# Eight of the 22 up-projection column pairs as a 2x2 block product with seven products

## The edit

Eight columns of the FFN (5, 7, ... 19, called paired) compute gate and up together. Their 1024 x 256 weights are taken as 2x2 blocks (upper and lower rows, up and gate columns), the activations as 2x2 blocks too (token halves, upper and lower features), and the 2x2 product is made with seven block products of 12 matmuls each (84) in place of eight (2 tiles, 96 matmuls). The sums that it needs are made on VectorE: sums of activation blocks once ("blend", with "blend_lo", in columns 0 to 3), sums of weight blocks for each paired column ("sums"), and the sums of the products in a buffer in SBUF ("pair_out", on ScalarE for products 1, 5, 6, 4 and on VectorE for 2, 3, 7). The low parts of the paired weights and of their sums are three splits ("pair_split": parts 0 and 1 of 1024 columns, part 2 of 1536). The down projection now goes in five groups (4, 4, 4, 4, 6 columns); two down tiles of the group before are done beside each column of the next one. The conv's prompt and sample rows are joined into one row of 560 columns, so each tap is one instruction and not two; the high part of the gated product moves from VectorE to ScalarE. Several semaphores are merged. In the diff's middle parts, the first of each pair of functions is ScalarE's, the second VectorE's.

```diff
...
-FFN_GROUPS = [range(0, 8), range(8, 15), range(15, 22)]
...
+FFN_GROUPS = [range(0, 4), range(4, 8), range(8, 12), range(12, 16), range(16, 22)]
+PAIRED = list(range(5, 20, 2))
...
+def make_ffn_order():
+
+    order = []
+    for g, group in enumerate(FFN_GROUPS):
+        for j, i in enumerate(group):
+            beside = [(f"down{g - 1}", "add", n) for n in (2 * j, 2 * j + 1)] if g and j < 4 else []
+            if i in PAIRED:
+                q = PAIRED.index(i)
+                order += [("prod", q, r) for r in (1, 2, 5, 6)] + beside[:1]
+                order += [("prod", q, r) for r in (3, 7)] + beside[1:] + [("prod", q, 4)]
+            else:
+                order += [("up", "gate", i), ("up", "up", i)] + beside
+    return order + [(LAST_DOWN, "add", n) for n in range(KT)]
...
+    def split_next(n):
+        return [("w_hi", n + 2)] if n + 2 < len(TILES) else [], [("w_lo", n + 2)] if n + 2 < len(TILES) else []
+
+    s.append(("pair_load", 0))
+    at = 0
+    for j, (phase, kind, n) in enumerate(FFN_ORDER):
+        if phase == LAST_DOWN:
+            break
+        if phase == "prod":
+            q, r, i = kind, n, PAIRED[kind]
+            s.append(("prod", q, r))
+            if r == 2:
+                s.append(("pair_out", q, 1))
+            if r == 5:
+                s += [("pair_out", q, 2), ("pair_split", q, 1)]
+            if r == 6:
+                s.append(("pair_out", q, 5))
+            if r == 7:
+                s.append(("pair_out", q, 3))
+            if r == 4:
+                s += [("pair_out", q, 4), ("pair_load", q + 1), ("up_in", i, 1), ("taps", i, 1), ("gate", i), ("act", i)]
             continue
+        f = TILE[phase, kind, n]
+        hi, lo = split_next(f)
+        s.append(("tile", f))
+        if phase != "up":
+            q = FFN_ORDER[j - 1][1] if FFN_ORDER[j - 1][0] == "prod" else None
+            if q is None:
+                s += hi + lo + [("add", f)]
+                if FFN_ORDER[j - 1][0] == "up" and FFN_ORDER[j - 1][2] + 1 in PAIRED:
+                    s.append(("pair_split", PAIRED.index(FFN_ORDER[j - 1][2] + 1), 2))
+            elif FFN_ORDER[j - 1][2] == 6:
+                s += hi + [("pair_out", q, 6)] + lo + [("add", f)]
+            else:
+                s += hi + [("pair_out", q, 7), ("up_in", PAIRED[q], 0)] + lo + [("taps", PAIRED[q], 0), ("add", f)]
+            continue
+        i, second = n, kind == "up"
+        soon = PAIRED.index(i + 1) if i + 1 in PAIRED else None
+        if not second and i == 0:
+            s.append(("norm", "up"))
+        s += hi + [("up_in", i, int(second))] + lo
+        if not second and 0 < i <= 4:
+            s.append(("blend_lo", i - 1))
+        s.append(("taps", i, int(second)))
+        if not second and soon is not None:
+            s += [("sums", soon), ("pair_split", soon, 0)]
+        if second:
+            s.append(("gate", i))
+            if i < 4:
+                s.append(("blend", i))
...
+            def product(q, r, latest):
...
+                for k in range(4):
+                    if r in (1, 2, 4):
+                        at, cols = (k, one) if r == 1 else (k + 4, one if r == 2 else two)
+                        act_h, act_l = d_hi[:, at, cols], d_lo[:, at, cols]
+                    else:
+                        mixed_at = {5: 0, 6: 1, 7: 2, 3: 3}[r]
+                        act_h, act_l = e_hi[:, k, mixed_at, :], e_lo[:, k, mixed_at, :]
+                    if r in (5, 6, 4):
+                        m = {5: 0, 6: 1, 4: 2}[r]
+                        w_h, w_l = t_hi[:, m, k, :], t_lo[:, m, k, :]
+                    else:
+                        m, at = {1: (0, k), 2: (0, k + 4), 7: (1, k), 3: (1, k + 4)}[r]
+                        w_h, w_l = p_hi[:, m, at, :], p_lo[:, m, at, :]
+                    joins = r in (6, 3, 7, 4)
+                    pe.matmul(out, w_h, act_h, start=(k == 0 and not joins), stop=False, skip_group_check=joins)
+                    pe.matmul(out, w_h, act_l, start=False, stop=False, skip_group_check=joins)
+                    mm = pe.matmul(out, w_l, act_h, start=False, stop=(k == 3), skip_group_check=joins)
+                mm.then_inc(part_done, 1)
 
             def turn(use, parts):
 
@@ -1105,7 +1273,7 @@
                 elif kind == "bias":
...
+                elif kind == "taps":
+                    i, j = step[1:]
                     if i and j == 0:
-                        act.wait_ge(sem("act_ready"), i)
+                        act.wait_ge(sem("gated"), i)
                     act.wait_ge(sem("up_pad_zero"), 1)
-                    act.wait_ge(sem("up_in"), 2 * i + 1 + j)
                     act.wait_ge(sem("f_prefix_in"), 2 * i + 1 + j)
-                    wait_tile_out(act, TILE["up", ("gate", "up")[j], i])
+                    wait_up_in(act, i, j)
                     act.wait_ge(sem("fvec_loaded"), 16)
...
+                elif kind == "gate":
+                    act.wait_ge(sem("conv_ffn_done"), 2 * arg + 1)
+                    act.activation(conv[:, 0, 0:CONV], conv[:, 0, 0:CONV], ACT.Silu).then_inc(sem("silu_done"), 1)
+                elif kind == "act":
+                    act.wait_ge(sem("gated"), arg + 1)
+                    wait_acts_free(act, arg)
+                    act.activation(a_hi[:, arg % KT, :], gated, ACT.Copy).then_inc(sem("act_hi"), 1)
...
+                elif kind == "blend_lo":
+                    act.wait_ge(sem("blend_raw"), arg + 1)
+                    act.activation(e_hi[:, arg, :, :], e_raw[:, arg, :, :], ACT.Copy).then_inc(sem("blend_hi"), 1)
+                elif kind == "pair_split":
+                    q, part = step[1:]
+                    if part == 0:
+                        act.wait_ge(sem("slot_landed1_0"), 16 * (PAGE_AREA.count(1) + q + 1))
+                    else:
+                        act.wait_ge(sem("sums_made"), q + 1)
+                    if q:
+                        wait_product(act, q - 1, (2, 7, 4)[part])
+                    src, dst = (t_raw[:, :, :, :], t_hi[:, :, :, :]) if part == 2 else (p_raw[:, part, :, :], p_hi[:, part, :, :])
+                    act.activation(dst, src, ACT.Copy).then_inc(sem("pair_hi"), 1)
...
+                elif kind == "add":
+                    out, held = proj[arg % 2], halves(x[:, TILES[arg]["i"], :])
+                    dve.wait_ge(tile_done, arg + 1)
+                    dve.tensor_tensor(held, out[:, :, 0:HALF], held, ALU.add).then_inc(tile_out[arg % 2], 1)
+                elif kind == "up_in":
+                    i, j = step[1:]
+                    pad = up_pad[:, j, i % 2, :]
+                    if i >= 2:
+                        dve.wait_ge(sem("conv_ffn_done"), 2 * (i - 2) + 1 + j)
...
+                    if i in PAIRED:
+                        q = PAIRED.index(i)
+                        y = y_pair[:, 1 - j, :]
+                        wait_pair_out(dve, q, 7)
+                        if j:
+                            wait_pair_out(dve, q, 4)
+                        mine, few, taken = prompt(y), samples(y), sem("pair_scaled")
+                    else:
+                        n = TILE["up", ("gate", "up")[j], i]
+                        dve.wait_ge(tile_done, n + 1)
+                        mine, few, taken = prompt_of(proj[n % 2][:, :, :]), samples_of(proj[n % 2][:, :, :]), tile_out[n % 2]
+                    dve.tensor_tensor(by_half(pad[:, 2:2 + SEQ]), mine, prompt(rstd), ALU.mult).then_inc(sem("up_in"), 1)
+                    dve.tensor_tensor(free_dims(pad, 4 + SEQ, [(6 * GB, 2), (6, GB), (1, DEC_SEQ)]), few, samples(rstd),
+                                      ALU.mult).then_inc(taken, 1)
+                elif kind == "taps":
+                    i, j = step[1:]
+                    n = j * FT + i
+                    pad, out = up_pad[:, j, i % 2, :], conv[:, j, 0:CONV]
+                    dve.wait_ge(sem("first_tap"), 2 * i + j + 1)
+                    dve.wait_ge(sem("fvec_loaded"), 16)
+                    done(dve.scalar_tensor_tensor(out=out, in0=pad[:, 1:1 + CONV], scalar=fvec[:, 2 * FT + n:2 * FT + n + 1],
+                                                  in1=out, op0=ALU.mult, op1=ALU.add))
+                    dve.scalar_tensor_tensor(out=out, in0=pad[:, 2:2 + CONV], scalar=fvec[:, 4 * FT + n:4 * FT + n + 1],
+                                             in1=out, op0=ALU.mult, op1=ALU.add).then_inc(sem("conv_ffn_done"), 1)
+                elif kind == "gate":
+                    dve.wait_ge(sem("silu_done"), arg + 1)
+                    dve.wait_ge(sem("conv_ffn_done"), 2 * arg + 2)
+                    side(dve.tensor_tensor(prompt(gated), by_half(conv[:, 0, 0:SEQ]), by_half(conv[:, 1, 0:SEQ]), ALU.mult))
+                    few = [free_dims(conv[:, j, :], 2 + SEQ, [(6 * GB, 2), (6, GB), (1, DEC_SEQ)]) for j in range(2)]
+                    dve.tensor_tensor(samples(gated), few[0], few[1], ALU.mult).then_inc(sem("gated"), 1)
+                elif kind == "act":
```

(97 more changed lines are left out.)

280 lines of the change are left out of this document (152 added, 128 removed).

## The computation

```python
def causal_dwconv(x, prefix, w, b):
    width = w.shape[0]
    t = x.shape[1]
    xp = jnp.concatenate([prefix.astype(x.dtype), x], axis=1)
    y = b
    for j in range(width):
        y = y + w[j] * xp[:, j:j + t]
    return y, xp[:, -(width - 1):]

def conv_ffn(h, prefix, w_up, conv_w, conv_b, w_down):
    up = h @ w_up
    c, new_state = causal_dwconv(up, prefix, conv_w, conv_b)
    g, u = c[..., :D_FF], c[..., D_FF:]
    return (jax.nn.silu(g) * u) @ w_down, new_state
```

## Where the time went without the edit

| what | before |
|---|---|
| time, median of 3 | 879.88 us |
| profiled execution: span | 878.5 us |
| TensorE (PE) busy | 859.9 us (98%), 6980 matmuls |
| VectorE (DVE) busy | 511.3 us (58%) |
| ScalarE (ACT) busy | 331.2 us (38%) |
| GpSimd (POOL) busy | 86.0 us (10%) |
| FFN stretch, 460 to 860 us: PE / DVE / ACT busy | 400.00 / 256.19 / 142.59 us, 3209 matmuls, granted clock 1.00 |
| PE's waits for other engines, 450 to 878 us | 0.5 us in all |
| chain that ended last | 83% PE, of it 63% the tile products at L1040 |

### Its profile

One profiled execution on the slowest core, in us unless ns is written; L12 is line 12 of the kernel. 1 busy time (PEld: TensorE's weight loads), 2 busy tenths in 40 slices (PEclk: granted clock), 3 DMA queues, 4 the chain that ended last, 5 costly groups with the idle time before them and its releaser, 6 DMA issues.

```text
span 878.5 us, 17322 instructions
## 1 busy us (share of the span) xinstructions
PE 859.9 (98%) x6980; PEld 810.9 (92%) x6980; DVE 511.3 (58%) x953; ACT 331.2 (38%) x606; POOL 86.0 (10%) x193
## 2 busy tenths in 40 slices
PE   7999999999999999999999999999999999999995
PEld 7888878789999999877999999999999999999994
DVE  6444346677584732465455887752587743677743
ACT  6301143465453611354344443421243422343442
POOL 2320000000000000000000221200121200122100
PEclk9999999999999999999999999999999999999998
DMA  9798698731134555498232332332332233322322
GB/s 304 253 347 301 225 324 319 240 98 48 51 98 136 173 202 186 168 346 326 65 97 72 97 96 74 96 97 73 96 96 75 87 85 94 96 97 72 101 63 101
DMA packets 47840, 131.23 MB, mean 149 GB/s; under 512 B 5683, under 2 KB 8247, under 8 KB 47506
## 3 DMA queue, kind: packets, MB, share of 16 engines
q1 hardware_dynamic: 45760, 124.40, 43.4%
q0 software_dynamic: 1712, 5.62, 1.8%
q10 hardware_dynamic: 290, 0.12, 0.1%
HBM read 123.12 MB, written 7.00 MB: 148 GB/s over the span
## 4 chain that ended last, share of the span: by engine, by line
PE 83%; DVE 1%; ACT 0%; issue 0%; DVEq 0%
PE proj L1040 63%; PE proj L997 3%; PE proj L1057 2%; PE proj L1059 2%; PE proj L1058 2%; PE score L1243 2%; PE score L1209 1%; PE T L1085 1%; PE T L1228 1%; PE score L1278 1%; PE proj L1180 1%; PE proj L1264 1%; PE proj L1143 1%; PE score L1264 1%; PE score L1297 0%
## 5 line engine op out<-in xcount | busy, mean ns | idle before, releaser
L1340 ACT ACTIVATE w_hi<-w_raw 128x1024 fp32r<-128x1024 f32 (+1 forms) x128 | 132.9, 1039 | 189.5 <-PE proj L1040 160.7
L1645 DVE TENSOR_TENSOR w_lo<-w_raw,w_hi 128x1024 fp32r<-128x1024 f32 (+1 forms) x128 | 154.0, 1203 | 37.8 <-ACT w_hi L1340 37.8
L1040 PE MATMUL proj<-a_hi,w_hi 128*128 128x272 f32 (+1 forms) x738 | 159.7, 291 | 6.1 <-DVE w_lo L1668 6.1
L1040 PE MATMUL proj<-a_hi,w_lo 128*128 128x272 f32 (+1 forms) x738 | 157.9, 288 | 0.0
L1040 PE MATMUL proj<-a_lo,w_hi 128*128 128x272 f32 (+1 forms) x738 | 157.9, 288 | 0.0
L1040 PE MATMUL proj<-d_hi,w_hi 128*128 128x272 f32 x704 | 145.2, 287 | 0.0
L1040 PE MATMUL proj<-d_hi,w_lo 128*128 128x272 f32 x704 | 144.8, 288 | 0.0
L1040 PE MATMUL proj<-d_lo,w_hi 128*128 128x272 f32 x704 | 144.6, 287 | 0.0
L1040 PEld LDWEIGHTS proj<-a_hi,w_hi 128*128 128x128 f32 x738 | 118.6, 190 | 12.5 <-DVE w_lo L1668 6.1
L1040 PEld LDWEIGHTS proj<-a_lo,w_hi 128*128 128x128 f32 x738 | 118.8, 190 | 0.0
L1040 PEld LDWEIGHTS proj<-a_hi,w_lo 128*128 128x128 f32 x738 | 118.1, 190 | 0.0
(11 more groups left out here) (299 smaller groups left out, 1228.0 us busy)
## 6 DMA issues: line engine op xcount, KB each, us to landing
w_raw<-in_w_up SPq DMA_DIRECT2D x44, 512.0 KB, 3.6
w_raw<-in_w_in SPq DMA_DIRECT2D x21, 512.0 KB, 3.9
early_pages<-in_cache_k SPq DMA_DIRECT2D x32, 256.0 KB, 5.8
pages<-in_cache_v SPq DMA_DIRECT2D x32, 256.0 KB, 5.5
c_pages<-in_cache_mem_k SPq DMA_DIRECT2D x16, 512.0 KB, 6.7
c_pages<-in_cache_mem_v SPq DMA_DIRECT2D x16, 512.0 KB, 5.9
w_raw<-in_w_down SPq DMA_DIRECT2D x16, 448.0 KB, 3.3
pages<-in_cache_k SPq DMA_DIRECT2D x24, 256.0 KB, 5.3
```

What stands on the lines that cost most here:

```text
L1040: mm = pe.matmul(tile_banks(n)[:, half, 0:width], wt, act[:, k, half * HALF:half * HALF + width], start=(k == 0 and a == 0), stop=(k == w[ ...
L1340: act.activation(w_hi[:, n % W_HI_RING, 0:kt, :], w_raw[:, n % W_RING, 0:kt, :], ACT.Copy).then_inc(w_hi_ready, 1)
L1645: dve.tensor_tensor(w_lo[:, n % W_RING, 0:kt, :], w_raw[:, n % W_RING, 0:kt, :], w_hi[:, n % W_HI_RING, 0:kt, :].bitcast(F32), ALU.subtrac ...
```

## Measured

Slower: a run takes 1.1% more time than it did.

The changed kernel takes 889.96 us (median of 4, 887.37 to 890.89) against 879.79 us (879.63 to 880.75): ratio 1.0106, 95% interval 1.0088 to 1.0124, 10.2 us slower. The forecast was 883.5 us (range 871 to 893): the direction and the range held, the size was about a third of what came. The profiled spans are 888.3 and 878.5 us, 9.8 us apart.

A forecast was written before the change was run, and what follows sets the result against it. TensorE was taken to bound the FFN, with VectorE's fixed-order chain stalling it: about 15.5 us of stalls over eight pairs against 11.9 us saved, ending at 883.5 us, slightly slower, range 871 to 893.

The forecast's parts named there:

- The seven products save 11.9 us while TensorE is fed: FFN on TensorE: 12 matmuls fewer per paired column, 96 in all at 123.5 ns, 11.9 us less if TensorE stays fed.
- VectorE's order, not its load, is what stalls: FFN on VectorE: 27.3 us plus 5 us waiting fits 34.1 us on average; product 5 needs the weight sums' low part, made last.
- From product 7 to the next product 5: FFN, each pair: TensorE has 25.2 us of work, VectorE's chain takes about 27.0 us, so TensorE stalls 1.8 us.
- Stalls of 15.5 us in all: FFN, eight pairs: TensorE's stalls total about 15.5 us, the first one longer behind the blends, against 11.9 us saved.
- The sum has terms from the FFN alone: Whole kernel: 883.5 us came from FFN stalls of about 15.5 us against 11.9 us saved; no term before the FFN.
- The smaller down groups cost TensorE nothing: FFN down projection: the number of down matmuls stays the same, so groups of four cost only VectorE time.
- The way to the other side: FFN on VectorE: chain estimated 1.5 us too long per pair; stalls then about 3 us in all, 871 us; faster 0.38.

## Looking back

### Why the prediction was wrong in size and right in direction

The kernel became 10.2 us slower (879.8 to 890.0 us) for two reasons that have nothing to do with each other. The main one is in the FFN: the split of the weight sums (high part t_hi on ScalarE, low part t_lo on VectorE) stands last in the fixed orders of both engines, and TensorE waits for t_lo and for one down tile's low part 1.90 us a pair, more than a pair saves (1.37 us). With this split alone moved ahead of the activation's split, and no work left out, the kernel took 878.7 us, 11.3 us less. The second is one line meant for the last down tiles that also changed a tile of the input projection: with that line alone put back it took 886.4 us, and with that line alone added to the kernel before, 883.3 us. With both mended it took 874.7 us.

Step by step:

- *The seven products save 11.9 us while TensorE is fed (123.5 ns for each of 96 matmuls).* Nearly right. A 48-matmul up tile took 5.97 us and a 48-matmul down tile 6.01, so two columns took 35.9 us before (four of the one, two of the other); with VectorE's weight sums and paired low parts left out the changed kernel took 34.53, 125 ns a matmul. That is 1.37 us a pair, 11.0 in all.
- *VectorE's order, not its load, is what stalls; product 5 waits for t_lo.* Right. All eight first matmuls of product 5 started late, seven of them shown as released by t_lo (1.1 us each), and moving the split removed the wait in all pairs. What the prediction did not name is ScalarE's part: t_hi ended only when VectorE reached t_lo, and the run moved both. As for the load, VectorE was busy for 27.7 of the two columns' 36.4 us, where 27.3 had been estimated, and waited 4.4 us for ScalarE, where 5 had been.
- *From product 7 to the next product 5, VectorE needs 27.0 us and TensorE 25.2, so 1.8 us a pair.* Right: VectorE's chain took 27.05 us, product 7's last matmul began at 627.96 and product 5's first at 655.38, 27.4 us later, and the stall is 1.90 us. It is in two places, since the second down tile waits for its low part first (0.25 us shown, about 0.5 with run-out and restart).
- *Stalls of 15.5 us in all.* Somewhat low. The FFN grew by 5.7 us although 11.0 were saved, so 16.7 were lost: 7 x 1.90 = 13.3 in the later pairs and about 3.4 in the first pair and the small rest; in the first pair waits of 1.32 and 1.16 us are shown. The forecast for the FFN was 3.6 us, the measured 5.7.
- *The sum has terms from the FFN alone.* This is the step that failed. It put at nothing, without a reason, 4.1 us of the profiled span that are lost before the FFN, so that a forecast of 3.7 us met 10.2. The count of weight rows begun ahead for "halved" tiles went from half to all but one. That list holds the first u tile of the input projection too, so 18 more matmuls stand ahead of the second sample group's attention scores. These came 1.92 us later, TensorE waited 2.65 us and not 0.35 for ScalarE's exponentials, and right behind that wait its granted clock fell: 0.77, 0.50 and 0.88 in the three slices of 2 us from 128 to 134 us, 1.00 there before the change. The dip made it about 1.5 us later still. The Trainium skill, page "TensorE: Matmul & The Clock Gate", Part 1, says that the array's clock is either full or half and that idleness brings the half; the trace agrees: one slice is at 0.50, which is 1.2 GHz, and those from 134 us on are at 2.4 GHz again. With the line put back alone the kernel took 3.6 us less and the clock stayed 1.00; 0.85 of the 4.1 us stayed, about 0.5 of it at the cross-attention's page matmuls, and the cause of that is open.
- *The smaller down groups cost TensorE nothing.* Not quite. Beside the products their second down tile still waits for its low part, 3.3 us in eight shown waits, about 0.5 us a pair with run-out and restart. With all columns unpaired in the new order the kernel took 921.7 us: 35.9 us of TensorE's waits, at 17 places, for a PSUM bank that VectorE empties behind a whole column.
- *The way to the other side: a chain 1.5 us shorter a pair, by overlaps or shorter waits, gives about 871 us.* The chain as built was not shorter, but the mechanism was real. Taking the stall at product 5 away by order gives 878.7 us with the early loss in it and 874.7 without it; about 0.5 us a pair is still lost at the down tile.

### What to carry to other kernels

When a change takes work from a full TensorE and hands it to an engine that follows a fixed order, compare the chain from release to release (here 27 us against 25) and not only the busy totals (VectorE was busy for 30.6 of 40 us, which looked safe). Put what TensorE needs next ahead of what it needs later, above all into a gap where that engine waits for a third one: moving one split (1.47 us on ScalarE, 1.76 us on VectorE) took the kernel from 1.1% slower to 0.15% faster. And a condition that names a set (`arg in HALVED`) has to be read with all members of the set; compare a landmark ahead of the changed stage in both traces first, since a shift there is a separate cause.

### What the runs showed of the hardware that was not expected

- A 2.65 us gap in TensorE's work cost about 1.5 us more through the clock. From 120 to 140 us the granted clock was 0.91 in three of the kernels with that gap (the changed one, the one with the split moved, and the one before with the u tile's line added), 0.83 in a fourth (with the weight sums left out), and 1.00 in all four with a gap of 0.35 us. The gaps of 1.1 us in the FFN, one every 36 us, left it at 1.00.
- Joining rows pays in fixed cost: a tap took 0.75 + 0.25 us as two instructions of 512 and 32 columns, and 0.81 us as one of 560. The Trainium skill, page "VectorE: DVE Perf Modes", section "The TRN2 errata — SBUF-src ops pay a fixed extra latency per instruction", says that VectorE's instructions with sources in SBUF take a fixed extra time each, whatever their size; the trace agrees that there is a fixed part: 246 ns for 32 columns and 752 for 512 are 1.05 ns a column and 0.21 us fixed.
- A matmul of 272 columns starts every 124 to 125 ns, in whole tiles (two banks in turn) and in products (one bank) alike: the 34.53 us for 276 of them are 125.1 ns each.
